# The fourth tile of each layer gets its own accumulator bank, and the weight splits around it are reordered

**Profiler page.** How to read it: one execution, slowest core, us unless ns; L and a number is a source line. 1 busy time by engine, 2 the same in 40 slices (tenths; PEclk the granted TensorE clock), 3 DMA queues, 4 the chain that set the end, 5 groups by cost and what they waited for, 6 DMA issues and landing times.

```text
span 2525.8 us, 31567 instructions
## 1 busy us (share of the span) xinstructions
PE 2423.5 (96%) x11542; PEld 1975.4 (78%) x11542; DVE 1262.4 (50%) x1789; ACT 890.6 (35%) x1344; POOL 396.3 (16%) x391
## 2 busy tenths in 40 slices
PE   4999999999999999999999998799999999999997
PEld 2778888788888778888788886688877888887886
DVE  8655543366446555543366546525245444444333
ACT  4422222365223422223365224322224444444221
POOL 6400000033003300000042003003002122222000
PEclk8999999999999999999999999999999999999998
DMA  3355554212322455554212222322321222222331
GB/s 139 134 178 172 170 183 140 83 56 63 99 91 67 154 171 171 182 175 133 75 59 69 94 88 100 117 93 99 99 90 61 77 81 75 75 82 90 135 100 75
DMA packets 78280, 277.69 MB, mean 110 GB/s; under 512 B 8832, under 2 KB 9088, under 8 KB 77824
## 3 DMA queue, kind: packets, MB, share of 16 engines
q1 hardware_dynamic: 61344, 213.29, 25.8%
q0 software_dynamic: 16864, 63.45, 7.4%
HBM read 268.31 MB, written 8.39 MB: 110 GB/s over the span
## 4 chain that ended last, share of the span: by engine, by line
PE 80%; issue 9%; DVE 6%; POOL 3%; ACT 2%; DMA 0%; DVEq 0%; ACTq 0%; SPq 0%; POOLq 0%
PE bank L308 25%; PE bank L310 25%; PE bank L309 25%; POOL sum L393 1%; DVE w_lo L303 1%; ACT w_hi L293 1%; PE bank L1853 1%; DVE x_lo L1012 1%; POOL probs L380 1%; PE bank L1783 1%; PE bank L1917 0%; DVE x_res L1559 0%; DVE squares L1018 0%; PE bank L1918 0%; POOL rope_sum L416 0%
## 5 line engine op out<-in xcount | busy, mean ns | idle before, releaser
L310 PE MATMUL bank<-x_hi,w_hi 128*128 128x512 f32 x2928 | 1146.3, 391 | 0.0
L309 PE MATMUL bank<-x_hi,w_lo 128*128 128x512 f32 x2928 | 1145.2, 391 | 0.0
L308 PE MATMUL bank<-x_lo,w_hi 128*128 128x512 f32 (+1 forms) x2416 | 968.3, 401 | 45.5 <-DVE x_lo L1012 18.3
L303 DVE TENSOR_TENSOR w_lo<-w_raw,w_hi 128x1024 fp32r<-128x1024 f32 x390 | 493.9, 1269 | 826.8 <-ACT w_hi L293 825.4
L293 ACT ACTIVATE w_hi<-w_raw 128x1024 fp32r<-128x1024 f32 x390 | 407.5, 1048 | 986.0 <-PE bank L310 970.3
L310 PEld LDWEIGHTS bank<-x_hi,w_hi 128*128 128x128 f32 x2928 | 549.4, 188 | 120.9
L309 PEld LDWEIGHTS bank<-x_hi,w_lo 128*128 128x128 f32 x2928 | 550.7, 188 | 113.5 <-issue 2.4
L308 PEld LDWEIGHTS bank<-x_lo,w_hi 128*128 128x128 f32 (+1 forms) x2416 | 454.8, 188 | 145.9 <-issue 35.9
L308 PE MATMUL bank<-mix_lo,w_hi 128*128 128x512 f32 x640 | 252.1, 394 | 1.3 <-issue 1.0
L380 POOL TENSOR_SCALAR probs<-probs,stats 128x128 f32<-128x128 f32 (+3 forms) x128 | 138.7, 1089 | 677.4 <-DVE stats L1296 677.3
L308 PEld LDWEIGHTS bank<-mix_lo,w_hi 128*128 128x128 f32 x640 | 120.3, 188 | 26.8 <-issue 1.7
(11 more groups left out here) (296 smaller groups left out, 2191.2 us busy)
## 6 DMA issues: line engine op xcount, KB each, us to landing
w_raw<-stream SPq DMA_DIRECT2D x390, 512.0 KB, 3.4
ada_w<-wada POOLq DMA_DIRECT2D x96, 512.0 KB, 4.6
x_res<-xT SPq DMA_DIRECT2D x16, 256.0 KB, 5.4
x_res_spill<-x_res POOLq DMA_DIRECT2D x8, 512.0 KB, 7.4
x_res<-x_res_spill POOLq DMA_DIRECT2D x8, 512.0 KB, 7.1
outT<-x_res SPq DMA_DIRECT2D x16, 256.0 KB, 2.3
cond_b<-cond POOLq DMA_DIRECT2D x2, 1024.0 KB, 5.3
row_params<-rows POOLq DMA_DIRECT2D x1, 1536.0 KB, 7.4
```

The source lines that it names most:

```text
L303: nc.vector.tensor_tensor(out=WL[:, slot, :cols[n]], in0=RAW[:, slot, :cols[n]], in1=WH[:, slot, :cols[n]].bitcast(F32), op=ALU.subtract). ...
L308: nc.tensor.matmul(out, wh, xl, start=first, stop=False)
L309: nc.tensor.matmul(out, wl, xh, start=False, stop=False)
L310: return nc.tensor.matmul(out, wh, xh, start=False, stop=last)
```

**Old kernel.**

- median of 3 runs: 2529.3 us (2528.15 to 2529.69)
- the profiled execution, its time: 2527.39 us
- its span: 2525.8 us
- TensorE matmul (PE): 2423.5 us, 96% of the span
- VectorE (DVE): 1262.4 us, 50%
- ScalarE (ACT): 890.6 us, 35%
- GpSimd (POOL): 396.3 us, 16%
- TensorE in the chain that ended last: 80%
- mean granted TensorE clock: 0.985

**Reference program.**

```python
h = layernorm(x, emb_ln_g, emb_ln_b)
for l in range(2):                       # layers 0 and 1
    proj = h @ w_in[l]                   # 39 column tiles; the first ones: kv_lat (2), q_lat (4), k_rope
    kv_lat, q_lat = rmsnorm(kv_lat), rmsnorm(q_lat)
    ...                                  # attention, pooling and convolution mixers, gates
    h = layernorm(ALPHA * h + mix @ w_out[l] + b_out[l], ln_g[l], ln_b[l])
...
z = (rms_norm(h) * (1 + scale) + shift) @ w_in_2     # tiles 0 to 7: v_a, then u_a, g_a, ...
y_a = gating(gelu(u_a), gelu(v_a)) * silu(g_a)
```

**Modification.** Tile 3 is computed into bank 3 in layers 0 and 1 and into bank 5 in B2, and no longer waits for the reads of tile 1. ScalarE splits the first unit of tile 3 ahead of the copy of tile 0 and the second one behind the reads of tile 0; both units of tile 4 are split behind the reads of tile 1. VectorE follows the same order of units. The last call of `fill` in a layer issues 26 identity matmuls instead of 16.

```diff
-FIRST_BANKS = (0, 1, 4)
+FIRST_BANKS = (0, 1, 4, 3)
+FIRST_BANKS_2 = (0, 1, 4, 5)
...
         def ahead(m):
-            return {0: 3, 1: 4, 2: None}.get(m, m + 2)
+            return m + 2 if m > 2 else None
...  ScalarE, layers 0 and 1
                     if ahead(m):
                         split(l, ahead(m))
+                    if m == 0:
+                        split(l, 3, (0,))
                     act.wait_ge(w_used, step_done(l, m) if m > 2 else first_done(l, m))
-                    bank = PS[m % 2] if m > 2 else PS[FIRST_BANKS[m]]
+                    bank = PS[m % 2] if m > 3 else PS[FIRST_BANKS[m]]
...
+                    if i == 0:
+                        split(l, 3, (1,))
                     if i == 1:
+                        split(l, 4)
                         lat_sd(l, 0)
...  ScalarE, B2
+                if s == 0:
+                    split(B2, 3, (0,))
                 act.wait_ge(w_used, step_done(B2, s) if s > 2 else first_done(B2, s))
-                bank = PS[s % 2] if s > 2 else PS[FIRST_BANKS[s]]
+                bank = PS[s % 2] if s > 3 else PS[FIRST_BANKS_2[s]]
...
+                if s == 0:
+                    split(B2, 3, (1,))
+                elif s == 1:
+                    split(B2, 4)
...  VectorE, layers 0 and 1
+                    if i == 0:
+                        split(l, 3)
                     if i not in (0, 2):
...
+                    if i == 1:
+                        split(l, 4)
                     if i == 1:
                         lat_norm(0)
...  VectorE, B2
+                if s < 2:
+                    split(B2, 3 + s)
...  TensorE
                 def in_tile(m, mid={}, i=0):
-                    if m != T_KR:
+                    if m not in (T_KR, 3):
                         pe.wait_ge(S["in_ev"], taken(l, m - 2) + 2 * i)
-                    tile(l, m, m % 2 if m != T_KR else 7, rows=P if m != T_KR else ROPE, mid=mid, i=i)
+                    tile(l, m, {T_KR: 7, 3: FIRST_BANKS[3]}.get(m, m % 2), rows=P if m != T_KR else ROPE, mid=mid, i=i)
...
                 norm_sums(l + 1)
-                fill(16)
+                fill(26)
...
             for s in range(3, T2_U + 2):
-                pe.wait_ge(S["in2_ev"], s - 1)
-                tile(B2, s, s % 2, mid={1: [lambda: va_trans(0)] if s == 3 else [],
+                if s > 3:
+                    pe.wait_ge(S["in2_ev"], s - 1)
+                tile(B2, s, s % 2 if s > 3 else FIRST_BANKS_2[s], mid={1: [lambda: va_trans(0)] if s == 3 else [],
```

**Effect.** The kernel needs nearly the same time, 0.43% less.

The changed kernel takes 2517.87 us (median of 5 runs, 2516.73 to 2517.93) against 2528.81 us of the kernel before on the same chip: 10.9 us less, a ratio of 0.9957 with a 95% interval of 0.9946 to 0.9967. It is faster, by less than the 15.5 us forecast, and only 0.1 us inside the upper end of the range, 2518 us. The profiled execution took 2517.92 us, its span is 2516.2 us where the one before had 2525.8 us. PE is busy for 2426.2 us, again 96% of the span.

What follows compares the result with a forecast made beforehand. TensorE was taken to set the time nearly everywhere except at the seams. Waits of 11.5 us plus 3 x 1.5 us of clock gave 16.0, about 15.5 after 0.2 us each kept: 2529.3 - 15.5 = 2513.8 us, range 2510.5 to 2518.

Steps and rivals of the forecast that it cites:

- the 15.5 us forecast: Over the three seams: 11.5 us of waits plus 3 x 1.5 us of clock, less 0.2 us per change of tile or bank.
- That TensorE stood still before tile 3 because of ScalarE's reads: Before tile 3, TensorE waits for ScalarE's reads of tile 1: 7.4 us over layers 0 and 1, 4.1 us in B2.
- That each stop also costs about 1.5 us at the lower clock: Behind the stop, eight starts take 3.35 us, not 1.84 us: 1.5 us lost, estimated the same for the other two seams.
- That removing this dependency would give back all of it: At the three seams, tile 3 no longer waits for bank 1: waits and clock loss saved, about 15.5 us.
- nothing in the new order is awaited sooner than it is ready: Around tile 3, nothing that ScalarE does in its new order comes late for whoever needs it; no loss counted.
- eight steps are far more time than the second unit of tile 3 needs: Inside tile 3, its second weight unit is needed eight steps later, far longer than one copy and one subtraction take.
- the strongest way to the other side: Work moved behind the reads stops tile 3 midway as long as at its start; extra matmuls delay layers; about 2531 us; slower: 0.02.
- 5 us each: Seams of layers 0 and 1: 7.4 us of waits together, 1.5 us of clock each, perhaps 0.2 us each kept.
- 5.4 us: Seam of B2: 4.1 us of wait plus 1.5 us of clock, of which a change of bank may keep 0.2 us.
- That the ten extra identity matmuls bring nothing: Before layer 1: about 2.3 us of matmuls fit a 2.70 us wait; some 1.5 us of clock gain is lost waiting; counted 0.
- at the third tile's second unit: In layer 1, VectorE releases this unit at 830.2, where TensorE already waits 0.48 us; the clock gain becomes longer waiting there.

**Why the prediction was right about the direction and wrong about the cause.**

A seam here is the passage from the first three tiles of a layer to tile 3. In layers 0 and 1 it is timed from the end of tile 0 to the broadcast of the first RMS norm inside tile 3, in the second block from the end of tile 0 to the end of the first half of tile 3.

**The main cause.** The 10.9 us come from the order in which ScalarE and VectorE do their work around the reads of the first two tiles; the own bank adds nothing measurable to it. With the new order and tile 3 still in bank 1 the kernel took 2517.4 us, with the whole change 2517.9 us, and with the own bank alone 2525.5 us, against 2528.0 us before (2528.8 us on the chip of the whole change). Before, ScalarE split the second unit of tile 3 ahead of the copy of tile 0 and both units of tile 4 ahead of the copy of tile 1, and ended its square of tile 1 4.9 us after the end of tile 0. Now one split stands between, and the square ends after 3.0 us. In the second block the order also took a load of ScalarE's function table, 1.28 us, out from between the end of tile 0 and the first Gelu: with the new order alone the stop there fell from 4.14 to 0.76 us. With this order the bank won another 0.5 us in the seam of layer 0 and 1.0 us in that of the second block, and lost 1.0 us in layer 1. The order of ScalarE and that of VectorE were changed together in every run, so their shares are not known.

**That TensorE stood still before tile 3 because of ScalarE's reads** was right: 3.69, 3.68 and 4.14 us in the three seams. That each stop also costs about 1.5 us at the lower clock was right in size: where the stops vanish altogether, with the whole change and GpSimd's scaling delayed, the seams are 5.4, 5.6 and 5.8 us shorter, 1.7 to 1.9 us more than the stops. With the new order alone the stop is 1.73 us, the matmuls behind it have the full clock, and layer 0's seam is 3.3 us shorter, more than the 2.0 us by which the stop shrank. The matmul page of the Trainium skill, "TensorE: Matmul & The Clock Gate", section "HAM oscillation — how this bites in real kernels", says that in its example the waits of TensorE between bursts make it start each burst at the lower clock. These rows agree for the stop of 3.69 us and show no fall for the one of 1.73 us, but one behind the wait of 1.16 us of the whole change in layer 1, so the length of a stop alone does not decide here.

**That removing this dependency would give back all of it** failed in layers 0 and 1. The step that failed was the sentence that nothing in the new order is awaited sooner than it is ready. Eight steps into tile 3 TensorE needs the sum of the squares of tiles 0 and 1, and VectorE adds them behind a subtraction that takes 4.8 us instead of 1.2 us. The prediction had also said that eight steps are far more time than the second unit of tile 3 needs for its copy and its subtraction; in layer 0 the unit was ready 0.1 us too late. With tile 3 starting at once, TensorE came to the sums 1.3 and 1.2 us too early, and in layer 1 the clock fell behind the wait. This is the stop in the middle of tile 3 that the prediction named as the strongest way to the other side, at a third of the length that it gave. The seams gained 3.8 and 2.6 us where I had put 5 us each. The second block (B2), which has no such sum, gained 5.8 us where I had put 5.4 us.

**What made VectorE late** was not in the prediction at all: GpSimd scales the residual in 16 operations just then. With that scaling delayed by 18 us the subtraction took 1.23 us, the wait at the sums vanished, and the seams fell from 12.50 and 13.95 us to 10.96 and 10.95 us; over the three seams this is 16.7 us less than before, a little over the 15.5 us that the prediction had put on the change. The term was thus sized rightly for a kernel in which VectorE is free. Only there does the bank count in layers 0 and 1: with the scaling delayed but tile 3 in bank 1 their seams are 13.0 us again, so it is worth 5.1 us over three seams. While GpSimd holds VectorE up, in layers 0 and 1 it only moves the stop from the start of tile 3 to its middle, from 3.7 to 3.6 and 3.4 us with the old order. In B2, with the old order, the bank alone gained 5.3 us of the seam, but no time of the kernel that can be told from none came of it. That VectorE waits for GpSimd's scaling is shown by this; the delay had a price of its own. Loads that VectorE needs are issued behind the scaling, it waited 6.9 us for one of them, and TensorE then waited 2.1 us in layer 0 and 0.9 us in layer 1 for a later sum, where it had not waited; the kernel as a whole took 2514.8 us, which the intervals do not separate from the 2517.9 us of the whole change.

The page "SBUF — State Buffer" of the Trainium skill, section "Who interferes with whom", says that VectorE and GpSimd share a pair of ports to SBUF and that a `tensor_tensor` with both inputs in SBUF contends with GpSimd's reads. The trace agrees: 4.83 us with both inputs in SBUF beside GpSimd's scaling, 1.23 us without it.

**That the ten extra identity matmuls bring nothing** was right, and so was the reason in kind. They hold the clock up at the start of layer 1, where the first 18 matmuls are started in 4.0 us and not in 5.5 us, and TensorE waits for VectorE right behind them; the way from the first matmul to the end of tile 0 takes 34.4 us with 26, with 16 and before. With 16 the kernel took 2517.7 us. The wait came back sooner than I had put it: at the third low part of the activations (x_lo), 5.5 us in, not at the third tile's second unit.

**That nothing would be lost outside the seams** was left unsaid and was wrong by 3.0 us in the profiled execution: 12.2 us gained in the seams, 0.4 us ahead at the first one, and 9.6 us less span. What of it could be followed is TensorE's clock falling at another place or for longer behind idle times that are in both kernels, as in layer 1's attention, where the lead shrinks by 1.1 us. How much of this repeats from run to run was not measured.

**The number** stayed in its range by 0.1 us, and that is in part luck: the seams gave 12.2 us where the prediction had 15.5 us (its terms add up to 15.4), and a further 3.0 us were lost where it had put nothing. The two errors together happened to be no larger than the room that the range left.

**What to carry to other kernels.**

Before a buffer is spent to remove a wait, look at what the releasing engine does before it releases: moving splits behind short reads gave the whole gain here, and the bank nothing measurable on top of it. When a stop is removed, go on to the next thing that the engine asks for, with the durations as they are in that stretch of the trace and not with the typical ones; a subtraction of 1.2 us that takes 5.8 us beside GpSimd was already in the trace of the kernel before, hidden behind ScalarE. And work of GpSimd that nobody waits for can still hold VectorE up; but before it is moved, look at what GpSimd issues behind it: the loads behind the scaling came 8.3 us later here, and waits of 2.1 and 0.9 us followed.

**What the runs showed of the hardware that was not expected.**

VectorE's subtraction is not slowed in proportion: it ends inside the record of the last operation of GpSimd's series, which is more than twice as long as the others, as if it had got in just ahead of it. GpSimd's 16 scalings run without a break from 84.21 to 96.00 in the changed kernel. Half of them take 0.69 us or less, and the last one, from 94.36 on, takes 1.64 us; the subtraction that starts at 90.61 ends at 95.44. In layer 1 the series ends at 845.21 and the subtraction at 844.65; with the new order alone they end at 96.39 and 95.83. The distance is 0.56 us each time, wherever the subtraction began. It can also be GpSimd that is held: with the scaling delayed the same 16 operations took 17.34 us in layer 0, one of them 2.73 us, and two subtractions beside them took 2.36 us together, as long as two without GpSimd. In both cases the series was running when the subtraction came. Which of the two yields, and why, stays open.

```profile
L406 POOL TENSOR_SCALAR x_res<-x_res,cols x16: 686/688/1642, 84.2 to 94.4; 128x512 f32<-128x512 f32 x16
...
L407 POOL TENSOR_SCALAR x_res<-x_res,cols x16: 688/698/2731, 102.2 to 118.8; 128x512 f32<-128x512 f32 x16
...
102.18 17.34 POOL L407 TENSOR_SCALAR x_res<-x_res,cols 128x512 f32<-128x512 f32 x16 [17.93 <-DVE latents L1107]
105.47 2.36 DVE L304 TENSOR_TENSOR w_lo<-w_raw,w_hi 128x1024 fp32r<-128x1024 f32 x2 [3.40 <-ACT w_hi L294]
```

The first two rows give the shortest, the middle and the longest of the 16 in ns, the first for the changed kernel, the second with the scaling delayed.

Whether the clock falls behind a short wait is worth as much as a small change. The changed kernel and the one with 16 identity matmuls have the same instructions in layer 0 and the same wait of 1.29 us at the sums, and still its seam took 12.50 us in the one profiled execution and 14.09 us in the other. The granted clock between 96 and 102 us, the last but two of the numbers, was 1.00 in the first and 0.72 in the second:

```profile
96.00:102.00 6.00, 5.41 (x32) 4.78 (x33) 3.94 (x9) 0.69 (x2) 0.00 (x0) 1.00 0.80 244
96.00:102.00 6.00, 6.00 (x23) 4.98 (x24) 3.33 (x8) 0.69 (x2) 0.00 (x0) 0.72 0.78 258
```
